# Two 32-byte pads around the normalised activations of a one-core transformer block

### What does this kernel compute?

```python
h = rmsnorm(x, mix_norm_w[i])
u = h @ w_in[i]                                  # 2048 -> 5664 columns
...
y_fox = fox_attention(q, k, v, f_logit, fox_forget_bias[i])
y_ssd = ssd_mixer(xs, Bm, Cm, z, dt_raw, ...)
x = x + jnp.concatenate([y_fox, y_ssd], axis=-1) @ w_out[i]

h = rmsnorm(x, ffn_norm_w[i])
g, up = jnp.split(h @ w_gate_up[i], [D_FF], axis=-1)
g = causal_dwconv(g, ffn_conv_w[i], ffn_conv_b[i])
x = x + (jax.nn.silu(g) * up) @ w_down[i]

h = rmsnorm(x, ple_norm_w[i])
gate = jax.nn.sigmoid(h @ w_ple_gate[i])
x = x + gate * (p[i] @ w_ple_proj[i])
return rmsnorm(x, final_norm_w)
```

### Which lines change?

A tensor of 8 float32 values per partition (32 bytes) is made ahead of hHi and hLo, and another behind them. Nothing reads or writes the two. So hHi and hLo stand 32 bytes further, and w_raw, w_hi, w_lo and all that follows, the arena with it, 64 bytes further. xT stays where it was.

```diff
         xT = sb("xT", [P, KD, T])
+        half_line = sb("half_line", [P, 8])
         hHi, hLo = sb("hHi", [P, KD, T], F32R), sb("hLo", [P, KD, T], F32R)
+        line_rest = sb("line_rest", [P, 8])
         w_raw = sb("w_raw", [P, RING, CHUNK])
         w_hi, w_lo = sb("w_hi", [P, RING, CHUNK], F32R), sb("w_lo", [P, RING, CHUNK], F32R)
         ident = sb("ident", [P, P])
```

### What did one profiled run look like?

The page is one execution under the profiler, slowest core; times in us unless marked ns, Lnnn a source line. Parts: engine busy times, 40 slices in busy tenths (PEclk is TensorE's granted clock), DMA queues, the critical chain, the costliest instruction groups (busy, mean ns, idle before and its releaser), DMA issues.

```text
span 1287.8 us, 25067 instructions
## 1 busy us (share of the span) xinstructions
PE 1270.0 (99%) x9952; PEld 1223.6 (95%) x9952; DVE 843.5 (65%) x1068; ACT 601.8 (47%) x771; POOL 81.9 (6%) x80
## 2 busy tenths in 40 slices
PE   8999999999999999999999999999999999999997
PEld 6999998789999999999999999999999999999885
DVE  7898778678677666756665665676665464646554
ACT  4444555556444443444443444443444343434555
POOL 7100000001212100000000000000001010101000
PEclk9999999999999999999999999999999999999999
DMA  7465555434656566666666666666555656566662
GB/s 234 146 194 168 168 147 148 128 100 132 198 174 201 182 181 184 188 182 179 181 182 184 186 180 180 180 182 186 184 185 176 196 164 211 167 208 198 200 191 98
DMA packets 122052, 227.05 MB, mean 176 GB/s; under 512 B 11488, under 2 KB 12548, under 8 KB 121860
## 3 DMA queue, kind: packets, MB, share of 16 engines
q1 hardware_dynamic: 121988, 226.15, 57.9%
HBM read 224.03 MB, written 2.10 MB: 176 GB/s over the span
## 4 chain that ended last, share of the span: by engine, by line
PE 96%; DVE 2%; DMA 0%; ACT 0%; issue 0%; SPq 0%; ACTq 0%; DVEq 0%
PE ps L314 27%; PE ps L315 27%; PE ps L316 27%; PE ps L341 4%; PE ps L343 4%; PE ps L342 4%; DVE hLo L1172 1%; PE ps L727 1%; DVE w_lo L299 1%; PE ps L730 1%; PE ps L771 1%; PE ps L754 0%; PE ps L784 0%; PE ps L741 0%; DMA w_raw<-in_w_in 0%; PE ps L769 0%
## 5 line engine op out<-in xcount | busy, mean ns | idle before, releaser
L299 DVE TENSOR_TENSOR w_lo<-w_raw,w_hi 128x1024 fp32r<-128x1024 f32 x413 | 508.1, 1235 | 366.5 <-ACT w_hi L294 363.7
L294 ACT ACTIVATE w_hi<-w_raw 128x1024 fp32r<-128x1024 f32 x413 | 436.4, 1058 | 538.9 <-PE ps L316 495.1
L314 PE MATMUL ps<-hHi,w_hi 128*128 128x256 f32 x1984 | 565.4, 285 | 6.1 <-DVE hLo L1172 6.1
L315 PE MATMUL ps<-hLo,w_hi 128*128 128x256 f32 x1984 | 562.0, 283 | 0.0
L316 PE MATMUL ps<-hHi,w_lo 128*128 128x256 f32 x1984 | 562.0, 283 | 0.0
L314 PEld LDWEIGHTS ps<-hHi,w_hi 128*128 128x128 f32 x1984 | 380.9, 192 | 7.7 <-DVE hLo L1172 7.6
L315 PEld LDWEIGHTS ps<-hLo,w_hi 128*128 128x128 f32 x1984 | 381.0, 192 | 0.0
L316 PEld LDWEIGHTS ps<-hHi,w_lo 128*128 128x128 f32 x1984 | 380.9, 192 | 0.0
L314 PE MATMUL ps<-actHi,w_hi 128*128 (+1 forms) x704 | 196.9, 280 | 0.0
L316 PE MATMUL ps<-actHi,w_lo 128*128 (+1 forms) x704 | 196.9, 280 | 0.0
L315 PE MATMUL ps<-actLo,w_hi 128*128 (+1 forms) x704 | 196.9, 280 | 0.0
(11 more groups left out here) (233 smaller groups left out, 1000.7 us busy)
## 6 DMA issues: line engine op xcount, KB each, us to landing
w_raw<-in_w_gate_up SPq DMA_DIRECT2D x176, 512.0 KB, 4.0
w_raw<-in_w_in SPq DMA_DIRECT2D x88, 512.0 KB, 3.7
w_raw<-in_w_down SPq DMA_DIRECT2D x88, 512.0 KB, 4.6
w_raw<-in_w_out SPq DMA_DIRECT2D x32, 512.0 KB, 4.9
w_raw<-in_w_ple_gate SPq DMA_DIRECT2D x32, 512.0 KB, 4.7
w_raw<-in_w_ple_proj SPq DMA_DIRECT2D x4, 512.0 KB, 5.7
out_x<-out_tok SPq DMA_DIRECT2D x8, 256.0 KB, 3.1
xtok<-in_x SPq DMA_DIRECT2D x3, 512.0 KB, 8.2
```

The source lines that it names most:

```text
L294: act.activation(parts(n)[0], w_raw[:, n % RING, :], ACT.Copy).then_inc(w_hi_made, 1)
L299: dve.tensor_tensor(lo, w_raw[:, n % RING, :], hi, ALU.subtract).then_inc(w_lo_made, 1)
L314: pe.matmul(dst, hi, opHi(k), start=start and m % 2 == 0, stop=False, skip_group_check=True)
L315: pe.matmul(dst, hi, opLo(k), start=False, stop=False, skip_group_check=True)
```

### What were the times without the change?

| | before |
|---|---|
| time, median of 3 runs | 1289.56 us |
| span of the profiled execution | 1287.8 us |
| PE (matmul) busy | 1270.0 us, 99% |
| PEld (weight load) busy | 1223.6 us, 95% |
| DVE (VectorE) busy | 843.5 us, 65% |
| ACT (ScalarE) busy | 601.8 us, 47% |
| chain that ended last | PE 96%, DVE 2% |
| granted clock of TensorE, mean | 0.997 of full speed |
| DMA | 227.05 MB, 176 GB/s |

### What was predicted before the run?

The prediction took TensorE to bound the kernel. Its one counted term, 15.5 us from 5952 matmuls moving h, was taken from 1289.6 us to give 1274.1 us, range 1271.5 to 1281 us.

### What happened to the run time?

The kernel needs nearly the same time, 0.48% less.

| | before | after |
|---|---|---|
| time, median of 4 runs each | 1289.33 us | 1283.07 us (1282.69 to 1283.21) |
| ratio, 95% interval | | 0.9952 (0.994 to 0.9964) |
| span of the profiled execution | 1287.8 us | 1281.3 us |

The change made the kernel 6.3 us faster. The prediction was 1274.1 us with 1271.5 to 1281 as its range, so the direction was right, the time lies above the range, and the size is less than half of what was forecast.

A forecast was written before the change was run, and what follows sets the result against it.

The forecast's parts named there:

- What bounds the kernel: Where the change acts, TensorE sets the time: busy 1270.0 of 1287.8 us, 96% of the chain; VectorE is busy 65%.
- h is slower than mix and act because of the remainder at which it stands: Matmuls moving h take 120.0 ns a step, those moving act 117.3; the difference was put down to the remainder modulo 64.
- The two readings of it that were left open: h is slow either from its own remainder modulo 64, or from having the same one as the weights.
- After the change h stands as mix and act do, against the same weights, so either reading gives 117.3 ns.: Matmuls moving h were to go from 120.0 to 117.3 ns a step, under both explanations by remainder.
- The term of the sum: The 5952 matmuls that move h, at 2.6 ns less each: 15.5 us, all on PE's chain.
- mix had no term in the sum: Only the matmuls that move h were given a gain; no change in time was counted for those moving mix.
- The 512-column matmuls with h as weights: 168 for each of three lines and 24 in the last group: either way by 2.7 ns, 1.6 us at most; counted 0.
- The way to the other side: h's slower pace hangs on its SBUF region, so 32 bytes change nothing: 1289.6 us; within 0.2% had chance 0.09.
- the large term: The 15.5 us forecast for the 5952 matmuls that move h, at 2.6 ns each.

### Why was the prediction wrong?

The main cause of the outcome: in this kernel TensorE's step, from the start of one matmul to the start of the next, depends on the distance in SBUF between the operand that moves (h, mix or act) and the weight buffers. The change takes h from distance 0 modulo 256, where a matmul of 256 columns takes 120.0 ns, to distance 224, where it takes 118.33. With 32 bytes put between h and the weight buffers alone, and h not moved, the kernel took 1283.27 us against 1289.11, as the whole change does (1283.07 us), and PE ran 3383 matmuls in the 400 us in which it ran 3336 before. With h, the weights and all behind them moved by the same 32 or 64 bytes it took 1289.22 and 1289.12 us, as before. 5952 matmuls with h moving at 1.67 ns less make 9.9 us. mix (1.0 us), the input projection's matmuls with h as weights and 512 columns moving (0.5 us) and those of the last stage (1.8 us) gave 3.3 us of it back. 1289.6 - 9.9 + 3.3 is 1283.0 us.

Point by point:

- *What bounds the kernel.* Right. PE was 96% of the chain before and after, and was busy throughout every window from which a speed is read. In the gate and up projection the granted clock was 1.00 before and after, DMA moved 182 and 185 GB/s, and before the change the step was 120.0 ns whether ScalarE and VectorE were both idle or both busy.
- *h is slower than mix and act because of the remainder at which it stands.* Right in that its place is the cause, and it was readable from 120.0 against 117.3 ns in the trace of the kernel before. The two readings of it that were left open (its own remainder, or the one it shares with the weights) are told apart by the kernel in which everything stands 32 bytes further: h stayed at 120.0. It is the distance to the weights.
- *"After the change h stands as mix and act do, against the same weights, so either reading gives 117.3 ns."* This is the step that failed. It compared remainders modulo 64, of which there are two here, and took the pace of the one for the pace of the other. mix and act stood 160 bytes from the weights modulo 256, h now stands at 224. When the arena was moved by 64 bytes so that mix and act stood at 224 too, both went from 117.33 to 118.33 ns, and the kernel took 1291.87 us; with h placed 16384 bytes farther away but at 224 modulo 256 it ran the same 3383 matmuls in 400 us. And with 64 bytes of distance alone, which modulo 64 is nothing, the kernel took 1273.54 us. The term of the sum was 15.5 us and measured 9.9; that alone would have given 1279.7 us, inside the range. The working also followed h alone, though the change moves the weights and the arena by 64 bytes as well.
- *mix had no term in the sum.* Its distance to the weights was unchanged, but its step went from 117.33 to 118.67 ns, 1.0 us over 768 matmuls. What the runs show is that one distance can have several steady speeds: with the weights 128 bytes further and h 32, mix ran at 117.3 ns in six chunks of weights and, after two matmuls of another kind that sum squares, at 120.0 in the next 25; h then kept the 120.0 until the next such pair and ran at 118.67 behind it. So a stream can keep the speed it came with. In the change mix followed an h that ran at another speed than before; that this is why it took 118.67 is not shown.
- *The 512-column matmuls with h as weights, counted as 0 with at most 1.6 us either way.* Their steady step went from 226.7 to 233.3 ns, which cost 1.8 us in the last stage and 0.5 us in the input projection, 2.3 us in all and over the bound. 2.7 ns was the wrong size to carry over from 256 columns: it is 6.6 ns here.
- *The way to the other side: the pace hangs on the region of SBUF in which h lies, and 32 bytes change nothing.* It did not come true: h, left in its place, got faster when the weights moved by 32 bytes. The range ended at 1281 us; it held the shortfall of the large term, but not that of mix and of the 512-column matmuls on top of it.

The Trainium skill, "SBUF — State Buffer", section "SBUF: two separate sides", says that on the engines' side of SBUF PE never waits on anyone, and "TensorE: Matmul & The Clock Gate", section "Step-by-step: what each phase is for", that the moving operand and the weight load have two independent read ports. Taken as it reads, a distance between the two buffers should cost nothing, and the time would have stayed at 1289.3 us. The measurement decides: it fell to 1283.1, and to 1273.5 with 64 bytes. That the two reads meet somewhere is a guess from the numbers; no run shows it.

What stays open is the mechanism, and with it which of its speeds a stream takes at a given distance. That the period is 256 and no more is supported by agreements (h at 224 from two places 16384 bytes apart, and mix and act at 224, all with the same 24 single steps), not proved: no operand was moved by exactly 256 bytes. The speeds at one distance differ in what ran before them. From the output projection to the end of the down projection a speed at one distance changed only behind the two pairs of matmuls that sum squares: for mix and for h with the weights 128 bytes further and h 32, and for mix with h placed behind the weights. In the other kernels the same pairs left the speed as it was. In the input projection, too, matmuls of other kinds stand between the speeds. That such matmuls make the choice was not tried on purpose.

### What carries over to other kernels?

Where TensorE is busy without a gap and its clock is full, compare the start-to-start step of the same matmul with different operands: 1.7 ns in 120 on the matmuls with h moving came to 6 us of 1289 here, 2.2 to 6.7 ns came to 16 us with 64 bytes between h and the weights, and a pad between two buffers costs only its 32 or 64 bytes per partition. Only the distance between the moving operand and the weights counted, so a pad must stand between them, and each operand that shares the weight buffers has its own distance. Don't compute the gain from a rule of alignment or from another operand's speed: try several pads, because the steps lay between 113.3 and 120.0 ns, with no order in the distance that would have let one forecast them, and 64 bytes between h and the weights (one run, 1273.54 us) beat the change by 9.5 us.

### What did the runs show of the hardware?

- The steps are exact to a few hundredths of a ns over hundreds of microseconds, and repeat from chip to chip and run to run: 120.00, 118.67, 118.33, 117.78, 117.33, 116.67 and 113.3 ns for 256 columns. Where a mean isn't a whole number of ns the single steps form a pattern (116, 123, 117, 117, 122, ... after the change) that repeats from chunk to chunk, and operands at distance 224 have one and the same pattern. The 10 runs of the kernel with the weights 128 bytes further and h 32 lie within 0.5 us of each other.
- One distance can have several steady speeds (117.3, 118.67 and 120.0 ns at 160), and a speed lasts: 118.67 ns held for over 700 us, from h in the gate and up projection into act in the down projection, both at 160.
- The fastest stream seen, 113.3 ns for 256 columns with a weight load each, is near what the Trainium skill, "TensorE: Matmul & The Clock Gate", section "Back-to-back issue gap", gives for an isolated gap, 256 / 2.4 + 2.5 = 109.2 ns (an estimate from the page). The trace of before, at 120.0, is 10% above it.
- With 512 columns moving, distance 0 is the fast case and not the slow one: 226.7 ns at 0, 233.3 at 224, and 228.9 to 234.2 at the other distances tried. What is best for one shape is not for the other.
